# A transformer stack on one core: fewer depthwise taps on TensorE in seven groups and more in the last, and another order of loads and turns at the start

## Chip, cores, metric

One Trainium2 chip, one core. The metric is the device time of one execution in microseconds (us), the median over runs of the same kernel.

## What is computed

Input x is 256 tokens by 2048 channels in fp32. Two blocks follow each other; the part that matters here is the head of the first:

```python
h = rmsnorm(x, norm1_g)
u = h @ w_in + b_in                      # 2048 -> 4096
val, gate = split(u); u = val * sigmoid(gate)
u = causal_dwconv(u, dw) + dw_b          # 31 taps per channel
u = silu(layernorm(u, ln_g, ln_b))
x = x + (u @ w_out + b_out)
```

After it come a squared-ReLU MLP, a second block (projection, pooling, sparse attention, output projection) and a layer that gathers rows of two tables for 16 chosen experts per head.

## The kernel before, in words

Channels lie on partitions: 16 tiles of 128 channels by 256 tokens. Every dense product is made in fp32 accuracy from rounded parts: ACT rounds a piece of weights from `raw` into `w_hi` (`round_sub`, L781), POOL forms `w_lo` = raw - w_hi (L372), and PE sums hi*hi, hi*lo and lo*hi (L453 to L455). A group is 512 output columns in four PSUM banks; it has eight sub-steps of 256 input channels, and each sub-step is 24 matmuls of 256 columns. SP loads `raw` in four chunks of 1 MB per group, a new one when the two sub-steps of its slot have passed POOL. Semaphores set all order between engines; each engine runs its own list in order.

**The opening.** SP issues the identity table, x in four column parts (`xnat`), eleven small vectors (`vrow`), `rb`, the 31 rows of depthwise weights (`dwn`, L319: 31 partitions of 8 KB) and then the first four chunks of convolution weights (L295). ACT squares x with row sums (L821), takes a root, DVE scales x to `xsc` (L1196). PE turns the vectors (L482, L483), then the depthwise rows (L488), then x to channels (`to_channels`, L498, eight rounds over four PSUM tiles `misc`). ACT copies the turned vectors and depthwise rows (`VT`, `dwT`), rounds the first three sub-steps of weights, the third of which is in the second chunk, and then writes the high part of the activations `A` (L833). DVE multiplies by the gain (L1208) and writes the low part of `A` (`low_pair`, L1201), in turn with it, pair by pair. Group 0 of the product starts behind all eight rounds of `to_channels`. When it is over PE turns the unscaled x and makes eight bias rows (L515); DVE's convolution starts when ACT has copied these (`brow_ok`).

**The convolution.** Groups 0 to 7 each make two channel tiles of val and two of gate; the gate columns come first (`swap`). Per group ACT makes two sigmoids (L840) and the diagonals of the depthwise weights for TensorE (`diag`, L847). DVE forms val*gate in a padded row (`upad`, L1224), then goes through the taps that TensorE doesn't take, 27 per channel tile, one instruction each (L1233, L1239), and adds TensorE's partial sum (L1243). TensorE takes 4 taps per tile as matmuls with diagonal weights (`taps`, L526); `taps(g - 1)` stands in group g after its first sub-step. Behind the loop stand `taps(7)`, the means over channels (`column_means` over Z, 16 tiles, L471), and, when ACT has squared the centred Z, the same over T (the variance). Then root, reciprocal, silu and the output product.

On ACT, `ahead(g, ...)` rounds sub-steps 3 to 7 of group g and 0 to 2 of group g + 1; `gates(g)` comes behind it.

Of the kernel before, what the change touches and what calls it, by code (L numbers as in the profile page):

```python
# [25 lines left out]
P = 128  # L26
# [3 lines left out]
KT = D // P  # L30
# [3 lines left out]
PE_TAPS = 4  # L34
CONV_STEPS = 2 * (TAPS - PE_TAPS + 1)
LN_EPS, RMS_EPS = 1e-5, 1e-6
# [36 lines left out]
def build(nc, a, out):  # L73
    with ExitStack() as ctx:
# [4 lines left out]
        def at(name, offset, shape, dtype=F32):  # L79
            return nc.alloc_sbuf_tensor_at(name, [shape[0], *shape[1:]], dtype, offset=offset)  # L80
# [44 lines left out]
        diag = at("diag", o_z + 53 * KB, [P, 2, PE_TAPS, P])  # L125
# [166 lines left out]
        def _(sp):  # L292
# [13 lines left out]
            for c in range(4):  # L306
# [3 lines left out]
            VEC = (("norm1_g", V_N1), ("norm2_g", V_N2), ("final_g", V_FIN), ("cc_b_in", V_BV), ("cc_dw_b", V_DWB),  # L310
                   ("cc_ln_g", V_LNG), ("cc_ln_b", V_LNB), ("cc_b_out", V_BOUT), ("ln1_g", V_L1G),
                   ("ln1_b", V_L1B), ("pool_scale", V_PSC))
            for name, col in VEC:
                v = a[name].rearrange("(r c) -> r c", c=P) if name == "final_g" else a[name][0].rearrange("(r c) -> r c", c=P)
                sp.dma_start(vrow[col % P:col % P + v.shape[0], col // P, :], v).then_inc(
                    consts_in, 16)
            sp.dma_start(rb[:], a["rel_bias"]).then_inc(rows_in, 16)
            sp.wait_ge(pads_xeps_ok, 1)
            sp.dma_start(dwn[0:TAPS, :], a["cc_dw"][0]).then_inc(rows_in, 16)  # L319
# [111 lines left out]
        def _(pe):  # L431
# [53 lines left out]
            pe.wait_ge(rows_in, 32)  # L485
            pe.wait_ge(pads_xeps_ok, 1)
            for k in range(KT):
                last = nc.tensor.transpose(bank[1][:, 32 * k:32 * k + 32], dwn[:, k * P:(k + 1) * P], ident[0:32, 0:32])  # L488
            last.then_inc(vt_ps, 1)
# [12 lines left out]
            to_channels(xsc, x_ps, n_out["rms1"], 2)  # L502
            pe.wait_ge(vt_ok, 2)
            swap = (2, 3, 0, 1)
            groups(A_hi, A_lo, G_IN, 1, n_op["rms1"], order=swap)
            pe.wait_ge(n_out["rms1"], KT)
# [11 lines left out]
            def taps(g):  # L518

                pe.wait_ge(brow_ok, HEADS)  # L520
                pe.wait_ge(diag_ok, g * (2 * PE_TAPS) + 2 * PE_TAPS)
                for i in range(2):
                    pe.wait_ge(bank_free[2 + i], g + 2)
                    pe.wait_ge(conv_step, g * CONV_STEPS + (i + 1))
                    for j in range(PE_TAPS):
                        last = nc.tensor.matmul(misc[2 + i][:, 0:TOK], diag[:, i, j, :], upad[:, i, j:j + TOK],  # L526
                                                start=(j == 0), stop=(j == PE_TAPS - 1))
                    last.then_inc(taps_ps, 1)
# [3 lines left out]
            taps(7)  # L532
            pe.wait_ge(bank_free[0], 9)
            column_means(bank[0], Z, lambda k: pe.wait_ge(conv_step, CONV_STEPS * (k // 2 + 1)), n_mean["lnc"])
# [235 lines left out]
        def _(act):  # L770
# [46 lines left out]

            for c in range(4):
# [12 lines left out]
            for r in range(8):  # L831
                act.wait_ge(n_out["rms1"], 2 * r + 2)
                nc.scalar.copy(A_hi[:, 2 * r:2 * r + 2, :], T[:, 2 * r:2 * r + 2, :]).then_inc(n_hi["rms1"], 1)  # L833

            def gates(g):
# [9 lines left out]
                for i in range(2):  # L845
                    for j in range(PE_TAPS):
                        nc.scalar.activation(diag[:, i, j, :], ident, ACT.Copy,  # L847
                                             scale=dwT[:, bass.ds(2 * g + i, 1), j:j + 1].rearrange("p o j -> p (o j)")
                                             ).then_inc(diag_ok, 1)

            ahead(0, 32, 64)
# [13 lines left out]
            ahead(7, 8 * 32, landed(8))  # L865
            gates(7)
# [272 lines left out]
        def _(dve):  # L1139
# [57 lines left out]
            dve.wait_ge(vt_ok, 2)  # L1197
# [20 lines left out]

            dve.wait_ge(brow_ok, HEADS)
            with dve.Fori(0, 8) as g:  # L1220
# [6 lines left out]
                for n in range(CONV_STEPS):  # L1227
                    j, i = n // 2 + PE_TAPS, n % 2
# [15 lines left out]
                dve.wait_ge(conv_step, g * CONV_STEPS + CONV_STEPS)  # L1244
# [439 lines left out]
```

## Time and profile before

| what | us |
|---|---|
| median of 3 runs | 2941.47 |
| lowest and highest run | 2940.84, 2953.98 |
| the profiled execution | 2955.0 |
| its span on the core | 2953.2 |
| PE busy | 2190.2 (74%) |
| DVE busy | 1965.0 (67%) |
| ACT busy | 1202.7 (41%) |
| POOL busy | 2128.3 (72%) |

Busy time is the time in which an engine has an instruction in work. The change touches only the first 320 us of the span or so, so shares of the whole span say little about it; the rows further down are from that stretch. "x16" of a PE line counts array passes: an fp32 matmul leaves two records, so the 8 matmuls of `taps` are x16.

### The profile page before, as it was taken

What the parts mean: (1) busy time and instruction counts of PE and PEld (TensorE: products, weight loads), DVE (VectorE), ACT (ScalarE), POOL (GpSimd) and SP (SyncE); (2) the same over time, 40 slices, a digit from 0 to 9 for tenths busy, and PEclk for the clock granted to TensorE, in tenths of its full rate; (3) what the DMA queues carried; (4) which work ended last, traced back from release to release, by engine and by line L of the source; (5) the groups of instructions that cost most, each with busy time, mean ns of one, the idle gap of its engine ahead of it and who ended that gap; (6) DMA issues with size and microseconds to landing.
All of it is one profiled execution on the core that took longest, in us unless ns stands there. A gap on an engine that the chain in (4) does not pass through costs nothing. (4 is left out here: it accounts for less than half of the span.)

```text
span 2953.2 us, 41971 instructions
## 1 busy us (share of the span) xinstructions
PE 2190.2 (74%) x12916; PEld 1944.7 (66%) x12916; DVE 1965.0 (67%) x3038; ACT 1202.7 (41%) x1938; POOL 2128.3 (72%) x1172
## 2 busy tenths in 40 slices
PE   5997899999999999999979300002330189999997
PEld 5997788888888888999869300001330168888885
DVE  2888322624426124374345999999999999888887
ACT  4443545454454544333434100005990054444443
POOL 3674588888888877577748587877878637777774
PEclk9998999999999999999989655555555599999998
DMA  5453355555555555354434699999999839999997
GB/s 178 157 163 99 121 193 183 187 185 188 185 184 189 182 168 178 129 196 147 160 112 157 247 396 383 407 365 378 399 395 412 321 107 339 333 323 324 316 323 258
DMA packets 231975, 713.74 MB, mean 242 GB/s; under 512 B 17417, under 2 KB 53825, under 8 KB 198721
## 3 DMA queue, kind: packets, MB, share of 16 engines
q1 hardware_dynamic: 168944, 364.43, 36.6%
q0 software_dynamic: 57344, 343.97, 30.0%
q10 hardware_dynamic: 5616, 4.46, 0.5%
q8 instruction: 37, 0.61, 0.1%
q14 instruction: 34, 0.28, 0.0%
HBM read 709.12 MB, written 3.67 MB: 241 GB/s over the span
## 5 line engine op out<-in xcount | busy, mean ns | idle before, releaser
L372 POOL TENSOR_TENSOR w_lo<-raw,w_hi 128x1024 fp32r<-128x1024 f32 x496 | 1203.1, 2442 | 434.3 <-ACT w_hi L781 432.5
L781 ACT CAST w_hi<-raw 128x1024 fp32r<-128x1024 f32 x496 | 516.2, 1050 | 720.3 <-PE bank L450 416.4
L388 POOL DMA_INDIRECT rows<-in_peer_u,ering x256 | 499.7, 1952 | 151.1 <-issue 70.1
L1517 DVE CUSTOM_DVE_ANT_0 rows<-rows,hnat 128x2048 f32<-128x2048 f32 x256 | 574.4, 2290 | 31.2 <-DMA rows<-in_peer_u,ering 19.3
L448 PE MATMUL bank<-B,w_hi 128*128 128x512 f32 x1280 | 455.3, 400 | 17.2 <-DVE B L1155 8.7
L448 PE MATMUL bank<-A,w_hi 128*128 128x512 f32 x1280 | 452.6, 399 | 0.3 <-POOL w_lo L372 0.3
L411 POOL DMA_INDIRECT vrows<-in_peer_v,vring x256 | 318.6, 1245 | 146.7 <-POOL vring L405 104.3
L453 PE MATMUL bank<-A,w_hi 128*128 128x256 f32 x1408 | 406.3, 289 | 15.2 <-DVE A L1155 9.1
L454 PE MATMUL bank<-A,w_hi 128*128 128x256 f32 x1408 | 402.8, 286 | 0.0
L455 PE MATMUL bank<-A,w_lo 128*128 128x256 f32 x1408 | 402.4, 286 | 0.0
L450 PE MATMUL bank<-B,w_lo 128*128 128x256 f32 x1280 | 360.2, 281 | 0.0
L1268 DVE TENSOR_TENSOR sq<-bank,T 128x256 f32<-128x256 f32 x128 | 54.3, 425 | 459.3 <-ACT T L888 459.1
L450 PE MATMUL bank<-A,w_lo 128*128 128x256 f32 x1280 | 359.4, 281 | 0.0
L715 PE MATMUL misc<-cst,coef 128*128 128x128 f32 x2 | 1.0, 476 | 480.8 <-DVE coef L1543 480.8
L715 PEld LDWEIGHTS misc<-cst,coef 128*128 128x128 f32 x2 | 0.4, 183 | 481.9 <-DVE coef L1543 481.9
L1076 ACT CAST v_hi<-v_raw 128x1024 fp32r<-128x1024 f32 (+1 forms) x256 | 206.8, 808 | 254.0 <-PE bank L761 180.0
L448 PEld LDWEIGHTS bank<-B,w_hi 128*128 128x128 f32 x1280 | 241.9, 189 | 79.1 <-POOL w_lo L372 10.8
L453 PEld LDWEIGHTS bank<-A,w_hi 128*128 128x128 f32 x1408 | 274.8, 195 | 18.5 <-DVE A L1155 9.5
L448 PEld LDWEIGHTS bank<-A,w_hi 128*128 128x128 f32 x1280 | 240.5, 188 | 60.6 <-POOL w_lo L372 0.6
L454 PEld LDWEIGHTS bank<-A,w_hi 128*128 128x128 f32 x1408 | 274.6, 195 | 0.3
L455 PEld LDWEIGHTS bank<-A,w_lo 128*128 128x128 f32 x1408 | 274.7, 195 | 0.0
L1564 DVE SCALAR_TENSOR_TENSOR rest<-vrows,coef,rest 128x576 f32<-128x576 f32 x256 | 209.1, 817 | 57.3 <-DMA vrows<-in_peer_v,vring 42.7
(240 smaller groups left out, 4107.1 us busy)
## 6 DMA issues: line engine op xcount, KB each, us to landing
raw<-in_mlp_w SPq DMA_DIRECT2D x128, 1024.0 KB, 5.1
v_raw<-in_peer_v SPq DMA_DIRECT2D x128, 736.0 KB, 6.4
raw<-in_w_in SPq DMA_DIRECT2D x40, 1024.0 KB, 5.1
raw<-in_cc_w_in SPq DMA_DIRECT2D x64, 512.0 KB, 4.8
raw<-in_cc_w_out SPq DMA_DIRECT2D x16, 1024.0 KB, 5.0
raw<-in_w_out SPq DMA_DIRECT2D x16, 1024.0 KB, 5.0
raw<-in_peer_wq SPq DMA_DIRECT2D x16, 1024.0 KB, 5.0
rows<-in_peer_u,ering POOLq DMA_INDIRECT x256, 9.4
```

Source lines behind the costliest of these rows:

```text
L372: nc.gpsimd.tensor_tensor(w_lo[:, s % 4], raw[:, s // 2, 2 * (s % 2):2 * (s % 2) + 2, :], w_hi[:, s % 4].bitcast(F32), ALU.subtract).then_ ...
L388: pool.indirect_dma_start(rows[:, j, :], None, table, bass.IndirectOffsetOnAxis(ering[:, half, j:j + 1], 0)).then_inc(row_in[j], 16)
L411: pool.indirect_dma_start(vrows[:, j, :], None, a["peer_v"][0], bass.IndirectOffsetOnAxis(vring[:, u, j % 2:j % 2 + 1], 0), element_offset ...
L448: nc.tensor.matmul(bank[m][:].rearrange("p (s t) -> p s t", s=2), wh, both[:, :, kt, :], start=(kt == 0), stop=False)
L450: last = nc.tensor.matmul(bank[m][:, TOK:2 * TOK], wl, hi[:, kt, :], start=False, stop=(kt == KT - 1))
L453: nc.tensor.matmul(dst, wh, hi[:, kt, :], start=(kt == 0), stop=False)
L454: nc.tensor.matmul(dst, wh, lo[:, kt, :], start=False, stop=False)
L455: last = nc.tensor.matmul(dst, wl, hi[:, kt, :], start=False, stop=(kt == KT - 1))
L781: nc.scalar.copy(w_hi[:, s % 4], raw[:, s // 2, 2 * (s % 2):2 * (s % 2) + 2, :]).then_inc(hi_done, 1)
L1076: nc.scalar.copy(v_hi[u % 2][:, cols], v_raw[:, u, cols]).then_inc(vhi_ok, 1)
L1517: V.tensor_tensor_reduce(out=rows[:, j, :], in0=rows[:, j, :], in1=hnat[:, t, :], scale=1.0, scalar=0.0, op0=ALU.mult, op1=ALU.add, accum_ ...
L1564: V.scalar_tensor_tensor(rest[:, t, :], vrows[:, j, :], coef[:, t, bass.ds((R - t * rounds) * RING + j, 1)], rest[:, t, :], ALU.mult, ALU. ...
```

## The change

1. `PE_TAPS` goes from 4 to 2 for groups 0 to 6, and group 7 takes `LAST_TAPS` = 11 on TensorE. DVE takes 29 and 20 taps per tile in their place. DVE's loop over eight groups becomes a loop over seven and a copy for the last. ACT makes the nine further diagonals of each tile of the last group between `ahead(7)` and `gates(7)`.
2. The eleven vectors, `rb` and `dwn` are issued by ACT ahead of its squares, no longer by SP ahead of the first weight chunks.
3. PE turns the depthwise rows no longer ahead of x but in group 0 ahead of its seventh sub-step (`hooks={6: turn_taps}`), into `misc[3]`; ACT copies them in the middle of `ahead(0)`, and DVE waits for them ahead of the convolution.

```diff
-PE_TAPS = 4
+PE_TAPS, LAST_TAPS = 2, 11
 CONV_STEPS = 2 * (TAPS - PE_TAPS + 1)
+LAST_STEPS = 2 * (TAPS - LAST_TAPS + 1)
...
 # SP
-            for name, col in VEC:
...
-                sp.dma_start(vrow[...], v).then_inc(consts_in, 16)
-            sp.dma_start(rb[:], a["rel_bias"]).then_inc(rows_in, 16)
-            sp.wait_ge(pads_xeps_ok, 1)
-            sp.dma_start(dwn[0:TAPS, :], a["cc_dw"][0]).then_inc(rows_in, 16)
...
 # PE
-            pe.wait_ge(rows_in, 32)
-            pe.wait_ge(pads_xeps_ok, 1)
-            for k in range(KT):
-                last = nc.tensor.transpose(bank[1][:, 32 * k:32 * k + 32], dwn[:, k * P:(k + 1) * P], ident[0:32, 0:32])
-            last.then_inc(vt_ps, 1)
+            def turn_taps():
+
+                pe.wait_ge(rows_in, 32)
+                pe.wait_ge(pads_xeps_ok, 1)
+                pe.wait_ge(n_out["rms1"], KT)
+                for k in range(KT):
+                    last = nc.tensor.transpose(misc[3][:, 32 * k:32 * k + 32], dwn[:, k * P:(k + 1) * P], ident[0:32, 0:32])
+                last.then_inc(vt_ps, 1)
...
             to_channels(xsc, x_ps, n_out["rms1"], 2)
+            pe.wait_ge(vt_ok, 1)
+            swap = (2, 3, 0, 1)
+            groups(A_hi, A_lo, G_IN, 1, n_op["rms1"], order=swap, hooks={6: turn_taps})
             pe.wait_ge(vt_ok, 2)
-            swap = (2, 3, 0, 1)
-            groups(A_hi, A_lo, G_IN, 1, n_op["rms1"], order=swap)
-            pe.wait_ge(n_out["rms1"], KT)
             to_channels(xnat, x_ps, x_ok, 1)
...
-            def taps(g):
+            def taps(g, n=PE_TAPS):
...
-                    for j in range(PE_TAPS):
+                    for j in range(n):
...
-            taps(7)
+            taps(7, LAST_TAPS)
...
 # ACT
+            for name, col in VEC:
...
+                act.dma_start(vrow[...], v).then_inc(consts_in, 16)
+            act.dma_start(rb[:], a["rel_bias"]).then_inc(rows_in, 16)
+            act.wait_ge(pads_xeps_ok, 1)
+            act.dma_start(dwn[0:TAPS, :], a["cc_dw"][0]).then_inc(rows_in, 16)
...
-            act.wait_ge(vt_ps, 2)
+            act.wait_ge(vt_ps, 1)
             nc.scalar.copy(VT[:], bank[0][:, 0:V_END]).then_inc(vt_ok, 1)
-            nc.scalar.copy(dwT[:], bank[1][:].rearrange("p (k j) -> p k j", j=32)).then_inc(vt_ok, 1)
...
+            def taps_in():
+
+                act.wait_ge(vt_ps, 2)
+                nc.scalar.copy(dwT[:], misc[3][:].rearrange("p (k j) -> p k j", j=32)).then_inc(vt_ok, 1)
+
+            ahead(0, 32, 64, middle=taps_in)
+            act.wait_ge(vt_ok, 2)
             gates(0)
...
             ahead(7, 8 * 32, landed(8))
+            tap_diagonals(7, range(PE_TAPS, LAST_TAPS))
             gates(7)
...
 # DVE
-            dve.wait_ge(vt_ok, 2)
+            dve.wait_ge(vt_ok, 1)
...
+            dve.wait_ge(vt_ok, 2)
             dve.wait_ge(brow_ok, HEADS)
...
+            with dve.Fori(0, 7) as g:
+                convolve(g, PE_TAPS, CONV_STEPS)
+            convolve(7, LAST_TAPS, LAST_STEPS)
```

## Rows read from the trace of the kernel before

**Rows 1.** Stages: span, PE, PEld, DVE, ACT, POOL busy (count), PE clock, DMA share, GB/s
```profile
37.00:61.00 24.00, 24.00 (x194) 24.00 (x193) 6.83 (x15) 11.97 (x15) 17.33 (x8) 0.95 0.46 142
...
77.00:264.00 187.00, 186.95 (x1456) 183.74 (x1456) 160.83 (x407) 79.22 (x123) 133.42 (x56) 0.99 0.51 161
264.00:289.00 25.00, 11.81 (x48) 9.43 (x48) 22.41 (x57) 1.80 (x7) 0.68 (x1) 0.78 0.10 36
```

**Rows 2.** Timeline of SP's queue, opening: start, length, queue, line, DMA, count
```profile
3.21 1.35 SPq L315 DMA_DIRECT2D vrow<-in_norm_g  x2
...
9.48 0.27 SPq L319 DMA_DIRECT2D dwn<-in_cc_dw  x1
9.80 17.91 SPq L295 DMA_DIRECT2D raw<-in_cc_w_in  x8
```

**Rows 3.** A stretch of 4 us in the opening, columns as in rows 1
```profile
16.00:20.00 4.00, 0.00 (x0) 0.00 (x0) 0.19 (x1) 0.00 (x0) 0.00 (x0) 1.00 0.06 27
```

**Rows 4.** Timeline of PE, opening
```profile
23.88 1.91 PE L488 MATMUL bank<-cst,dwn 32*128 32x32 f32 x16 [10.48 <-DMA dwn<-in_cc_dw]
...
25.72 4.40 PE L498 MATMUL misc<-cst,xsc 128*128 128x128 f32 x24
...
37.23 0.56 PE L453 MATMUL bank<-A,w_hi 128*128 128x256 f32 x1
```

**Rows 5.** Timeline of ACT, opening
```profile
5.64 0.63 ACT L821 ACTIVATE T<-xnat 128x512 f32<-128x512 f32 x1 [3.60 <-DMA xnat<-in_x]
...
29.07 1.04 ACT L781 CAST w_hi<-raw 128x1024 fp32r<-128x1024 f32 x1 [0.56 <-DMA raw<-in_cc_w_in]
30.02 1.13 ACT L833 CAST A<-T 128x512 fp32r<-128x512 f32 x2
```

**Rows 6.** Timeline of DVE and POOL, opening
```profile
13.71 2.48 DVE L1196 TENSOR_SCALAR xsc<-xnat,xstat 128x2048 f32<-128x2048 f32 x2
...
27.65 7.42 POOL L372 TENSOR_TENSOR w_lo<-raw,w_hi 128x1024 fp32r<-128x1024 f32 x3 [27.18 <-ACT w_hi L781]
...
33.57 2.05 DVE L1201 TENSOR_TENSOR A<-T,A 128x512 fp32r<-128x512 f32 x1
...
36.33 0.68 DVE L1201 TENSOR_TENSOR A<-T,A 128x512 fp32r<-128x512 f32 x1
```

**Rows 7.** Timeline of one convolution group (tiles of group 6, taps inside group 7)
```profile
236.99 1.10 DVE L1224 SCALAR_TENSOR_TENSOR upad<-bank,VT,sig 128x256 f32<-128x256 f32 x2 [3.47 <-PE bank L455]
...
238.91 19.67 DVE L1239 SCALAR_TENSOR_TENSOR misc<-upad,dwT,misc 128x256 f32<-128x256 f32 x50
...
240.06 3.33 PEld L526 LDWEIGHTS misc<-upad,diag 128*128 128x128 f32 x16
...
263.49 1.10 DVE L1224 SCALAR_TENSOR_TENSOR upad<-bank,VT,sig 128x256 f32<-128x256 f32 x2 [3.47 <-PE bank L455]
```

**Rows 8.** Waits from 77 to 264 us: in total, times, longest
```profile
DVE upad L1224 <- PE bank L455: 24.4, 7, 3.6
```

**Rows 9.** Timeline of ACT at the end of group 7
```profile
261.17 1.05 ACT L781 CAST w_hi<-raw 128x1024 fp32r<-128x1024 f32 x1 [1.83 <-PE bank L455]
262.12 1.02 ACT L840 ACTIVATE sig<-bank,VT 128x256 f32<-128x256 f32 x2
263.04 2.43 ACT L847 ACTIVATE diag<-cst,dwT 128x128 f32<-128x128 f32 x8
```

**Rows 10.** Timeline of PE behind group 7: means of Z, variance
```profile
269.10 6.21 PE L471 MATMUL bank<-Z,cst 128*128 128x256 f32 x28
286.56 2.07 PE L471 MATMUL bank<-Z,cst 128*128 128x256 f32 x4 [11.26 <-DVE Z L1243]
291.45 9.01 PE L471 MATMUL misc<-T,cst 128*128 128x256 f32 x32 [2.81 <-ACT T L800]
```

**Rows 11.** Two stretches of that time, columns as in rows 1
```profile
290.00:295.00 5.00, 3.55 (x8) 2.86 (x9) 3.71 (x4) 4.41 (x5) 0.00 (x0) 0.50 0.00 0
295.00:300.00 5.00, 5.00 (x24) 4.41 (x23) 0.00 (x0) 1.10 (x1) 0.00 (x0) 0.98 0.00 0
```

More of the change, by code:

```diff
@@ L124, in build @@
         sig = at("sig", o_z + 51 * KB, [P, 2, TOK])
-        diag = at("diag", o_z + 53 * KB, [P, 2, PE_TAPS, P])
+        diag = at("diag", o_z + 53 * KB, [P, 2, LAST_TAPS, P])
         relu = at("relu", o_z + 48 * KB, [P, 4, TOK])
@@ L516, in _ @@
                                  start=True, stop=True).then_inc(brow_ps, 1)
-            def taps(g):
+            def taps(g, n=PE_TAPS):
                 pe.wait_ge(brow_ok, HEADS)
-                pe.wait_ge(diag_ok, g * (2 * PE_TAPS) + 2 * PE_TAPS)
+                pe.wait_ge(diag_ok, g * (2 * PE_TAPS) + 2 * n)
                 for i in range(2):
@@ L524, in taps @@
                     pe.wait_ge(conv_step, g * CONV_STEPS + (i + 1))
-                    for j in range(PE_TAPS):
+                    for j in range(n):
                         last = nc.tensor.matmul(misc[2 + i][:, 0:TOK], diag[:, i, j, :], upad[:, i, j:j + TOK],
-                                                start=(j == 0), stop=(j == PE_TAPS - 1))
+                                                start=(j == 0), stop=(j == n - 1))
                     last.then_inc(taps_ps, 1)
@@ L531, in _ @@
                 group(A_hi, A_lo, g, n_op["rms1"], 0, 1, swap, {1: lambda: taps(g - 1)})
-            taps(7)
+            taps(7, LAST_TAPS)
             pe.wait_ge(bank_free[0], 9)
-            column_means(bank[0], Z, lambda k: pe.wait_ge(conv_step, CONV_STEPS * (k // 2 + 1)), n_mean["lnc"])
+            column_means(bank[0], Z, lambda k: pe.wait_ge(conv_step, CONV_STEPS * (k // 2 + 1) if k < 14 else 7 * CONV_STEPS + LAST_STEPS),
+                         n_mean["lnc"])
             column_means(misc[1], T, lambda k: pe.wait_ge(n_sq["lnc"], k // 4 + 1), n_var["lnc"])
@@ L815, in rms_tiles @@
                     nc.scalar.activation(xsq[:, m, :], X[:, k, :], ACT.Square).then_inc(n_sq[n], 1)
+            VEC = (("norm1_g", V_N1), ("norm2_g", V_N2), ("final_g", V_FIN), ("cc_b_in", V_BV), ("cc_dw_b", V_DWB),
+                   ("cc_ln_g", V_LNG), ("cc_ln_b", V_LNB), ("cc_b_out", V_BOUT), ("ln1_g", V_L1G),
+                   ("ln1_b", V_L1B), ("pool_scale", V_PSC))
+            for name, col in VEC:
+                v = a[name].rearrange("(r c) -> r c", c=P) if name == "final_g" else a[name][0].rearrange("(r c) -> r c", c=P)
+                act.dma_start(vrow[col % P:col % P + v.shape[0], col // P, :], v).then_inc(
+                    consts_in, 16)
+            act.dma_start(rb[:], a["rel_bias"]).then_inc(rows_in, 16)
+            act.wait_ge(pads_xeps_ok, 1)
+            act.dma_start(dwn[0:TAPS, :], a["cc_dw"][0]).then_inc(rows_in, 16)
             for c in range(4):
@@ L833, in _, with tap_diagonals @@
                 nc.scalar.copy(A_hi[:, 2 * r:2 * r + 2, :], T[:, 2 * r:2 * r + 2, :]).then_inc(n_hi["rms1"], 1)
+            def tap_diagonals(g, taps):
+                for i in range(2):
+                    for j in taps:
+                        nc.scalar.activation(diag[:, i, j, :], ident, ACT.Copy,
+                                             scale=dwT[:, bass.ds(2 * g + i, 1), j:j + 1].rearrange("p o j -> p (o j)")
+                                             ).then_inc(diag_ok, 1)
             def gates(g):
@@ L844, in gates @@
                     act.sem_inc(passed, 1)
[L845 to L851, printed above, removed]
+                tap_diagonals(g, range(PE_TAPS))
+            def taps_in():
[3 more added lines that the diff above has]
+            act.wait_ge(vt_ok, 2)
             gates(0)
@@ L1217, in tap, with convolve @@
                 return dwT[:, bass.ds(2 * g + i, 1), j:j + 1].rearrange("p o j -> p (o j)")
+            dve.wait_ge(vt_ok, 2)
             dve.wait_ge(brow_ok, HEADS)
-            with dve.Fori(0, 8) as g:
+            def convolve(g, first, steps):
                 for i in range(2):
@@ L1226, in _ @@
                                            ).then_inc(bank_free[2 + i], 1)
-                for n in range(CONV_STEPS):
-                    j, i = n // 2 + PE_TAPS, n % 2
+                for n in range(steps):
+                    j, i = n // 2 + first, n % 2
                     z = Z[:, bass.ds(2 * g + i, 1), :].rearrange("p o t -> p (o t)")
@@ L1243, in _ @@
                         V.tensor_tensor(z, z, misc[2 + i][:, 0:TOK], ALU.add).then_inc(conv_step, 1)
-                dve.wait_ge(conv_step, g * CONV_STEPS + CONV_STEPS)
+                dve.wait_ge(conv_step, g * CONV_STEPS + steps)
+            with dve.Fori(0, 7) as g:
+                convolve(g, PE_TAPS, CONV_STEPS)
+            convolve(7, LAST_TAPS, LAST_STEPS)
             centre("lnc", Z)
```

6 lines of the change are left out of this document (removed).

## The prediction

> **What bounds the kernel now.** The change ends at about 317 us of a span of 2953.2 us, so I read that stretch alone: first the table by stages, then the timelines of the opening, of one convolution group and of the end of group 7. What follows depends on it in order, so a us won there should be a us won at the end.
>
> From 77 to 264 us PE is busy 186.95 of 187 us at full clock, and from 37 to 61 us all of the time; DVE isn't (160.83 of 187) [rows 1]. The waits say the same: DVE waits for PE's banks once per group, seven times, 24.4 us in total [rows 8]. So the seven groups of the loop are PE's, and DVE has 3.47 us to spare in each period of 263.49 - 236.99 = 26.50 us [rows 7]. Behind the groups it is the other way round: PE has 11.26 us of idle time until DVE's last tiles come [rows 10].
>
> In the opening the last thing to come is a transfer. SP issues the depthwise rows at 9.48 us [rows 2]; PE gets them at 23.88 after 10.48 us of waiting [rows 4]. From 16 to 20 us the DMA share is 0.06, one of sixteen engines, at 27 GB/s [rows 3]: 31 rows of 8 KB, 254 kB, go through one DMA engine, which takes 254 / 27 = 9.4 us, and the first weight chunks queue up behind them there (SP's eight issues take 17.91 us [rows 2]). x has been scaled since 13.71 + 2.48 = 16.19 us [rows 6], but PE turns it only at 25.72, behind the depthwise rows [rows 4]. ACT's third rounding waits for the second chunk until 29.07, and only then it writes A, at 30.02 [rows 5]. Group 0 begins at 37.2 [rows 4].
>
> **Part 1, taps out of seven groups.** The 8 tap matmuls of a group take 3.33 us of PE [rows 7]. Half of them go: 1.66 us times 7 (taps(0) to taps(6), all inside PE's loop) = 11.6 us. DVE gets four steps more per group, at 19.67 / 50 = 0.39 us each [rows 7], 1.57 us. Its idle time was 3.47; it becomes 3.47 - 1.57 - 1.66 = 0.24 us. So PE stays the bound, barely; a step of DVE that is late by less than about 1 us is still covered, since PE's taps stand behind a first sub-step of a group. ACT makes 4 diagonals fewer per group, and POOL's 133.42 us of 187 [rows 1] become 133 of 175: neither decides. **-11.6**; if DVE is the bound after all, by up to 0.5 us a group, -8.
>
> **Part 2, the last group.** ACT's rounding at 261.17 ends at 262.2 and the sigmoids follow at 262.12 in a pipeline [rows 9]. Now 18 diagonals come between, at 2.43 / 8 = 0.304 us [rows 9], 5.5 us: sigmoids at 267.6 (1.02 us for both), and DVE, which waits for them ahead of its `upad`, starts at about 268.2 in place of 263.49, 4.7 us later. It has 14 steps fewer, 14 times 0.39 = 5.5 us. DVE is done 0.8 us earlier. PE's 22 tap matmuls are 44 passes of 3.33 / 16 = 0.208 us, 9.2 us from about 269.9 on (267.6 + 1.0 + 4 times 0.304, when the last four diagonals are ready), to 279.1. The 28 passes of means over Z take 6.21 us [rows 10] and now end at 285.3, just ahead of DVE's last tile at 285.7. So TensorE's larger share is hidden at full clock, with nothing to spare.
>
> **The clock at the end.** Before, PE idles 11.26 us, and its last four passes over Z take 2.07 us, 0.52 each, against 0.22 each of the 28 ahead [rows 10]; the variance begins at a granted clock of 0.50 (1.2 GHz of 2.4), which is back at 0.98 from 295 us on [rows 11], and its 32 passes take 9.01 us where 0.22 each would make 7.1. After, PE works nearly through up to the means, so those passes run at 2.4 GHz: 1.2 us less and 1.9 us less. Against this PE now stands idle for 6 us ahead of taps(7) in place of a short wait, and the clock may be low when they start. If half of the first 5 us or so of taps is lost, 2.5 us, the means end at 288.7, as before (288.6). I take that: 0 at the means, **-2.0** at the variance. Ends: -4 with no low clock, -1 with a longer one.
>
> **Part 3, the opening.** ACT's 13 issues cost what SP's did, 9.75 - 3.21 = 6.5 us [rows 2]; an estimate from their begin at 0.8 us puts their end at 7.3. ACT's first square was at 5.64 [rows 5], so squares, root and xsc are some 1.7 us later, 17.9 us. PE no longer waits for the depthwise rows, so this decides nothing as long as A waits for the second chunk. The depthwise rows are issued at about 7.3 in place of 9.48, 2.2 us earlier. The one engine that carries them still has the same bytes ahead of the second chunk. That chunk came 29.07 - 23.88 = 5.2 us after the depthwise rows; with them at 21.7 it lands at 26.9, 2.2 us earlier. The first chunk is then there before, POOL has its first two pieces behind it sooner, and the second low part of A, 2.05 us beside POOL's 7.42 us, takes 0.68 as the later ones do [rows 6]: 1.4 us. Group 0 starts 3.6 us earlier. In it PE turns the depthwise rows, 1.91 us [rows 4], now on the path, since group 0 has no idle time [rows 1]: +1.9. ACT's copy of them (as a write of A, 1.13 / 2 = 0.6 us [rows 5]) stands ahead of roundings for group 1, which have the 16 us of other PE work up to 77 us as cover. Sum **-1.7**. The ends: if x is held up (below) the start gains nothing, +1.9 to +3; if the chunks pass the depthwise rows, x decides: it can be turned at 17.9, before it was at 25.7 with group 0 at 37.2, 11.5 later, and some 2.1 of these were ACT's wait for the chunk; so group 0 starts at 27.3: -9.9 + 1.9 = -8.
>
> **Sum.** -11.6 - 2.0 - 1.7 = -15.3 us. The profiled execution of 2955.0 would be 2939.7. It lies 13.5 us over the median of the runs, 2941.47, from which I subtract the same 15.3: 2926.2. A measurement can tell about 0.5% from no change, 14.7 us: the forecast lies at this bound.
>
> **Rivals.**
>
> *The chunks pass the depthwise rows.* On a queue of their own the 31 rows needn't stop SP's queue; for it speaks that fifteen engines were idle from 16 to 20 us [rows 3]; against it, that a chunk has landed only when the shared engine's part has. Opening -8 in place of -1.7: -21.6, 2919.9 us. Chance 0.2.
>
> *x is held up.* The depthwise rows now start while x is on its way. If the shared engine serves them first, x's last quarter comes 9.4 us later, xsc is ready at 25.6 and PE turns x when it did before. Opening +1.9: -11.7, 2929.8. The Trainium skill, same page, section "Queues, rings and completion order", says that an engine takes its queues in turn, a whole packet of descriptors at a time; by this x's last quarter waits for one or two packets of 8 KB rows, so this rule is for the rival. Chance 0.2.
>
> *DVE becomes the bound.* 0.24 us per group is little; with a wake-up or a slower step it is gone. For it: that number. Against: a step takes 0.39 us in all groups. 7 times 0.5: -11.8, 2929.7. Chance 0.1.
>
> *Slower: TensorE's low clock holds from the idle 6 us ahead of taps(7) through the variance.* 44 passes at 0.42 = 18.5, then 32 at 0.43 = 13.8: means at 302.2 against 288.6, and the variance, 32 more at 0.43, ends 18 us later than before. -11.6 - 1.7 + 18 = +4.7: 2946.2. It is slower than before from the point where the low clock lasts over some 25 us of PE's work. Against: the clock came back at about 295 us, 4 us into the variance [rows 10, 11]. Chance 0.05.
>
> *The change doesn't do what it says* (taps not on PE's path): excluded by 186.95 of 187 us busy [rows 1].
>
> **How the numbers follow.** The forecast as summed has 0.45, with an own range of 2922 to 2931, about 0.55 of it past the bound of 2926.8. With 0.2 for the second case and a little of the others, faster by over 0.5% is 0.5; the held-up x, the late DVE and the other part of the forecast are within 0.5%, 0.46; slower by over 0.5% needs more than the low clock alone, 0.04. The range takes in the first three rivals and the ends of the opening: 2916 to 2934.
>
> **What would show it.** Tap records x8 of about 1.7 us in groups 1 to 7; the period of `upad` 24.8 us, DVE's wait 0.2 us or so; PE still busy all through. At the end sigmoids 5.5 us behind the last rounding, the last passes over Z at 0.22 us. In the opening the wait of ACT for the second chunk ending near 27 us, and group 0 near 33.6. It would be wrong if PE waits inside its loop, if the low clock lies over the means and the variance, or if PE waits for x.

## The result, and the profile after

The kernel after takes 2942.89 us (median of 20 runs, 2932.94 to 2957.93), the one before 2951.27 us (20 runs, 2940.84 to 2962.52): ratio 0.9968, interval 0.9955 to 0.9981, 0.3% less. The medians lie 8.4 us apart, the means 8.8. That is within 0.5%, and the time lies above the forecast's range. The profiled execution after took 2935.98 us (span 2934.2), 19.0 less than the one profiled before (span 2953.2). Both differences are true, and they don't agree: most of this text is about why.

I mark as the *head* all that lies ahead of DVE's first reading of a bank of the output product: 332.72 us before. In the profile after, the timeline has it here:

```profile
316.48 0.42 DVE L1280 TENSOR_TENSOR X<-bank,X 128x256 f32<-128x256 f32 x1 [14.62 <-PE bank L441]
```

The head is 16.2 us shorter where 15.3 were forecast. The stages after (columns as in [rows 1]):

```profile
16.00:20.00 4.00, 1.69 (x8) 1.69 (x9) 2.71 (x4) 0.00 (x0) 0.00 (x0) 1.00 0.07 29
37.00:61.00 24.00, 24.00 (x195) 23.83 (x194) 4.83 (x10) 11.04 (x13) 15.20 (x7) 0.93 0.43 134
77.00:249.00 172.00, 171.88 (x1379) 169.73 (x1379) 167.56 (x428) 69.16 (x92) 132.25 (x56) 1.00 0.54 172
249.00:274.00 25.00, 19.48 (x90) 16.73 (x88) 19.19 (x50) 7.04 (x24) 2.36 (x1) 0.93 0.12 42
```

**The opening**, timeline of ACT, PE, SP and DVE after:

```profile
3.21 22.57 SPq L296 DMA_DIRECT2D raw<-in_cc_w_in  x8
7.39 0.30 ACTq L822 DMA_DIRECT2D dwn<-in_cc_dw  x1
9.02 0.63 ACT L826 ACTIVATE T<-xnat 128x512 f32<-128x512 f32 x1
...
18.31 5.31 PE L492 MATMUL misc<-cst,xsc 128*128 128x128 f32 x24 [6.31 <-DVE xsc L1211]
24.55 1.99 ACT L776 CAST w_hi<-raw 128x1024 fp32r<-128x1024 f32 x2 [8.81 <-DMA raw<-in_cc_w_in]
27.05 1.04 ACT L776 CAST w_hi<-raw 128x1024 fp32r<-128x1024 f32 x1 [0.51 <-DMA raw<-in_cc_w_in]
28.00 1.13 ACT L837 CAST A<-T 128x512 fp32r<-128x512 f32 x2
...
35.23 0.56 PE L444 MATMUL bank<-A,w_hi 128*128 128x256 f32 x1
...
54.98 1.18 PE L482 MATMUL misc<-cst,dwn 32*128 32x32 f32 x16
...
75.75 0.88 DVE L1242 SCALAR_TENSOR_TENSOR upad<-bank,VT,sig 128x256 f32<-128x256 f32 x2 [33.84 <-ACT brow L873]
```

ACT's squares of x follow its table load with no wait for a transfer, and PE turns x at 18.31 us; before it did at 25.72 [rows 4]. So x isn't held up. But the casts still wait for the chunks of weights: the third comes at 27.05 (29.07 before [rows 5]), and A, group 0 and the first `upad` are each some 2 us earlier, 28.00, 35.23 and 75.75. The DMA share from 16 to 20 us is 0.07 (0.06 before [rows 3]): still one engine of sixteen. SP now begins to issue the chunks at 3.21 us, 6.6 us earlier than before [rows 2], and they come only 2.0 us earlier.

**A group**, timelines of DVE and of weight loads (x8 are four tap matmuls):

```profile
201.46 0.88 DVE L1242 SCALAR_TENSOR_TENSOR upad<-bank,VT,sig 128x256 f32<-128x256 f32 x2 [0.70 <-DVE Z L1261]
...
226.51 0.88 DVE L1242 SCALAR_TENSOR_TENSOR upad<-bank,VT,sig 128x256 f32<-128x256 f32 x2 [0.70 <-DVE Z L1261]
228.20 21.24 DVE L1257 SCALAR_TENSOR_TENSOR misc<-upad,dwT,misc 128x256 f32<-128x256 f32 x54
```

```profile
228.47 1.61 PEld L520 LDWEIGHTS misc<-upad,diag 128*128 128x128 f32 x8
```

And the waits of 70 to 250 us (line, releaser: us in total, times, longest):

```profile
DVE upad L1242 <- DVE Z L1261: 4.3, 6, 0.8
...
PEld bank L444 <- DVE upad L1242: 0.7, 3, 0.2
```

The period is 226.51 - 201.46 = 25.05 us, before 26.50 [rows 7]. DVE no longer waits for PE's banks (24.4 us in total before [rows 8]): it waits for itself at the turn of its loop, and PE for DVE, three times, 0.7 us.

**The end of group 7**, timelines:

```profile
247.84 1.05 ACT L776 CAST w_hi<-raw 128x1024 fp32r<-128x1024 f32 x1 [1.83 <-PE bank L446]
248.79 5.36 ACT L843 ACTIVATE diag<-cst,dwT 128x128 f32<-128x128 f32 x18
254.06 0.81 ACT L852 ACTIVATE sig<-bank,VT 128x256 f32<-128x256 f32 x2
254.63 0.88 DVE L1242 SCALAR_TENSOR_TENSOR upad<-bank,VT,sig 128x256 f32<-128x256 f32 x2 [3.75 <-ACT sig L852]
256.14 11.11 PE L520 MATMUL misc<-upad,diag 128*128 128x256 f32 x44 [5.52 <-ACT diag L843]
267.09 7.07 PE L462 MATMUL bank<-Z,cst 128*128 128x256 f32 x32
...
277.04 7.17 PE L462 MATMUL misc<-T,cst 128*128 128x256 f32 x32 [2.88 <-ACT T L795]
```

Diagonals, a late sigmoid, 44 passes, then the means with no gap: PE has no 11.26 us of idle time any more [rows 10], and the variance takes 7.17 us in place of 9.01. The second of these is partly luck. The same kernel in its next profiled execution:

```profile
277.88 8.70 PE L462 MATMUL misc<-T,cst 128*128 128x256 f32 x32 [2.88 <-ACT T L795]
```

There the granted clock was 0.76 from 275 to 280 us, where it was 1.00 in the execution above. In a third execution the variance took 8.74 us; before, 8.94 and 9.70 in the two other executions.

**Behind the head** the same instructions stand as before, and their time is another. In us, from the traces of three executions of either kernel (the first is the profile shown, the others come from the runs below); *gathers* is the time from the first gather of expert rows to the last:

| | before | | | after | | |
|---|---|---|---|---|---|---|
| head | 332.7 | 331.7 | 333.8 | 316.5 | 318.7 | 319.4 |
| head to the first gather | 1314.4 | 1314.4 | 1314.7 | 1298.9 | 1312.2 | 1314.1 |
| gathers | 1275.6 | 1277.4 | 1276.8 | 1288.5 | 1285.4 | 1281.9 |
| span | 2953.2 | 2953.3 | 2954.9 | 2934.2 | 2947.1 | 2946.0 |

The profile shown of after had luck in the middle (15.5 us less than before, which neither of the two others had) and lost 13 us in the gathers. The two other executions show what the runs show: 14 us won, 5 to 9 of them given back behind 1600 us.

### The profile page after: what moved, and what is told of

The parts are those of the page before. It is cut to its first block and busy times, and to the rows that moved or that the text cites. A ratio compares the mean times of both kernels' runs of the same rounds, so it can differ in the third digit from the quotient of the medians.

```text
span 2934.2 us, 41834 instructions
## 1 busy us (share of the span) xinstructions
PE 2168.3 (74%) x12888; PEld 1935.5 (66%) x12888; DVE 1985.0 (68%) x3052; ACT 1198.1 (41%) x1924; POOL 2140.9 (73%) x1172
## 5 line engine op out<-in xcount | busy, mean ns | idle before, releaser
L379 POOL DMA_INDIRECT rows<-in_peer_u,ering x256 | 504.7, 1972 | 150.8 <-issue 70.1
L439 PE MATMUL bank<-A,w_hi 128*128 128x512 f32 x1280 | 444.3, 392 | 0.0
L402 POOL DMA_INDIRECT vrows<-in_peer_v,vring x256 | 326.5, 1276 | 146.8 <-POOL vring L396 104.3
```

Source lines behind the costliest of these rows:

```text
L379: pool.indirect_dma_start(rows[:, j, :], None, table, bass.IndirectOffsetOnAxis(ering[:, half, j:j + 1], 0)).then_inc(row_in[j], 16)
L402: pool.indirect_dma_start(vrows[:, j, :], None, a["peer_v"][0], bass.IndirectOffsetOnAxis(vring[:, u, j % 2:j % 2 + 1], 0), element_offset ...
L439: nc.tensor.matmul(bank[m][:].rearrange("p (s t) -> p s t", s=2), wh, both[:, :, kt, :], start=(kt == 0), stop=False)
```

## The experiments

The expectations name theories by letters. A: the gain in the head is real, and the rest of the span varies from execution to execution by itself. B: what stands behind the head is fixed, and the changed kernel is slower there. C: the cut loop moves the code of DVE's later loops, and that costs the gathers some 9 us (C': any shift of the code does it). D: it is something else, or chance. E and F, for the plain loads: the gathers give the gain back, or it is lost elsewhere.

**Both kernels again**, two runs with no edit.

> The kernel before once more, to see how much of the 19.0 us between the two profiled spans is the change. Theory A (the gain of the first 317 us is real and about 16 us, and the rest of the span varies from execution to execution by itself): the first output product's first read-out comes at 332.7 +- 1 us again, and the later stages differ from the first profile by several us either way, above all between the first gather (1647.2) and the end. Theory B (what comes after 317 us is fixed, and the changed kernel is slower there): the first gather at 1647 +- 2 and the end at 2953 +- 2 again. Time ratio 1.000.

> The changed kernel once more. Theory A: first read-out at 316.5 +- 1, then the MLP groups at 22.17 us in this profile may as well be 22.6 as in the kernel before. Theory B: the 0.43 us per MLP group belong to the changed kernel and the gathers are slower by 10 us again (first gather at 1615, 689 us of expert dots). Time ratio 0.995 to 0.998.

Measured: before 1.0004 (0.9984 to 1.0024), after 0.9971 (0.9953 to 0.999). The middle of the execution has two paces. Windows of 700 to 900 us, in the order before, after as first profiled, after again:

```profile
700.00:900.00 200.00, 200.00 (x1134) 173.40 (x1133) 81.19 (x103) 95.05 (x135) 172.16 (x71) 1.00 0.56 186
```

```profile
700.00:900.00 200.00, 200.00 (x1156) 176.34 (x1155) 84.13 (x110) 98.02 (x141) 175.45 (x73) 1.00 0.58 189
```

```profile
700.00:900.00 200.00, 200.00 (x1134) 173.36 (x1133) 83.60 (x108) 96.63 (x139) 171.43 (x72) 1.00 0.57 187
```

PE is busy for all 200 us at a granted clock of 1.00 in each, and does 1134 or 1156 passes in them, 1.9% more. The second and third are the same kernel, so within one kernel this is chance: theory A holds for the middle, while the gathers, 1285.4 us, were slower again, as B has it. Over the 30 groups of the MLP the pace is worth some 12 us in one execution. Whether both kernels have the quick pace equally often is not shown: of all the executions profiled here it stands in 8 of the 10 with 11 or 9 taps in the last group, and in 1 of the 10 others.

**The taps alone**, with the opening of before.

```diff
-PE_TAPS = 4
+PE_TAPS, LAST_TAPS = 2, 11
...
+            with dve.Fori(0, 7) as g:
+                convolve(g, PE_TAPS, CONV_STEPS)
+            convolve(7, LAST_TAPS, LAST_STEPS)
```

> Only the split of the taps (2 and 11); opening as before. Theory A: local gain up to the first read-out 14 us (8 groups' worth of PE work less DVE's new bound, and the clock at the end), with the opening's 2 us missing: first read-out at 318.5. The time follows as far as noise lets it: ratio 0.995. Theory B: 10 us or less at the end, ratio 0.997 to 1.000.

Measured 0.996 (0.9937 to 0.9983), head 319.5 us: nearly all of the gain, though the opening is that of before.

**The opening alone**: the kernel after with four taps everywhere.

```diff
-PE_TAPS, LAST_TAPS = 2, 11
+PE_TAPS, LAST_TAPS = 4, 4
```

> Only the opening (vectors and depthwise rows issued by ACT, depthwise rows turned in group 0), with 4 taps in all eight groups. Both theories: first read-out at about 330.7, 2 us earlier than before (second chunk 2 us earlier, 1.2 us of turns in group 0 now on PE's path, clock of the bias rows either way). Ratio 0.999 to 1.000.

Measured 1.0015 (0.9996 to 1.0033), head 333.5 us. Group 0 began at 34.33 us, 2.9 earlier, but the first `upad` only 0.3 earlier, at 77.5, and the gathers took 1287.4 us, 11 more than before. What was left in this kernel with nothing to do with transfers was DVE's loop, cut in seven and one.

**The cut loop alone**: before, with only that.

```diff
-            with dve.Fori(0, 8) as g:
+            def convolve(g):
...
+            with dve.Fori(0, 7) as g:
+                convolve(g)
+            convolve(7)
```

> The kernel before, with nothing changed but DVE's convolution loop of eight groups cut into a loop of seven and a copy of the eighth group (58 more DVE instructions in the program, the same work). In the four profiles of kernels with that copy the stretch from the first gather to the last takes 1283 to 1288 us, in the two without it 1276 to 1277. Theory C (the copy moves the code of DVE's later loops, and that costs the gather stages about 9 us): first read-out at 332 as before, that stretch about 1286, ratio 1.002 to 1.003. Theory D (the gather stages depend on something else, such as the state that earlier stages leave, or on chance): the stretch stays at 1277, ratio 1.000.

Measured 1.0033 (1.0014 to 1.0052): slower, by 9.2 us in the means of the runs, with a head of 332.4 us, as before, and gathers of 1286.1, which fits C. Its interval lies above 1, but the kernel before came out at 1.0014 on the same chip (further down), so the runs alone don't separate the two.

**The opening with one loop**: the kernel of the opening alone, with `Fori(0, 8)` and no cut.

> The opening of the change with 4 taps in all groups and one DVE loop over eight groups. Theory C: the gather stretch is back at 1277, the ratio 1.000, where the kernel with the opening and the copy had 1.0015. Theory D with the opening as its cause: 1287 again and 1.0015.

Measured 1.0 (0.9979 to 1.0022), head 329.9 us, gathers 1281.5: between the 1277 of C and the 1287 of D.

**Two taps with one loop**, and no larger share in group 7.

```diff
-PE_TAPS = 4
+PE_TAPS = 2
```

> Only PE_TAPS = 2, in all eight groups, in one DVE loop; opening as before. Local: seven periods shorter by 1.6 us each, 11 us; the last group's DVE work 1.6 us longer, with sigmoids where they were; no more continuous work of PE at the end, so the low clock at the means and the variance as before. First read-out at 332.3 - 11 + 1.6 = 323. Theory C: gather stretch 1277 and the whole 9 us at the end, ratio 0.997. Theory D: 1277 or 1287, not tied to the copy.

Measured 0.9999 (0.9975 to 1.0022), head 325.0 us, 7.7 less, gathers 1284.1, 7.5 more. There is no cut loop here, so C, which had 1277, is wrong or not all of it. The head shows what the last group is for: without `LAST_TAPS` DVE ends its 58 steps late, PE idles 14.93 us and the granted clock is 0.50 from 270 to 285 us, so that the variance takes 9.47 us:

```profile
278.40 2.07 PE L471 MATMUL bank<-Z,cst 128*128 128x256 f32 x4 [14.93 <-DVE Z L1243]
283.28 9.47 PE L471 MATMUL misc<-T,cst 128*128 128x256 f32 x32 [2.81 <-ACT T L800]
```

**Before, once more**, on the chip of the last three.

> The kernel before, a third profile, as a control of the stage times: first read-out 332 +- 1, gather stretch 1277 +- 3 if that stretch is a property of the program, and anything from 1275 to 1288 if it is chance. Ratio 1.000.

Measured 1.0014 (0.9995 to 1.0034): equal kernels come out up to 0.15% apart.

**Instructions put ahead of DVE's convolution.** The cut loop adds 58 instructions to DVE's text ahead of everything later. Small writes of a tile that isn't in use yet move the later code as far, with no other change; DVE waits there anyway ([33.84 <-ACT brow L873] above).

```diff
+            for i in range(58):
+                V.memset(rstd[:, i:i + 1], 0.0)
             dve.wait_ge(brow_ok, HEADS)
```

> The kernel before with 58 memsets of one column (128x1) on DVE ahead of its wait for the bias rows, in the 34 us in which it stands idle: no work moves, only the code of DVE's later loops moves by the number of instructions that the copied group added. Theory C (place of DVE's code): gather stretch about 1284 to 1286 and the time from the last dot of one round to the first of the next 3.19 us, as with the copy, in place of 3.10; first read-out 332. Theory D (the copy itself, its work, or chance): 1277 and 3.10. Time by C +8 us, by D 0.

> The same with one memset in place of 58. The three kernels that differ from the one before in any way at all have a longer gather stretch (1281 to 1288), the three executions of the kernel before 1276 to 1277. Theory C': any shift of the code does it, so one instruction gives 1281 or more. Theory D: 1277.

Measured with 58: 1.0011 (0.9986 to 1.0035), gathers 1279.9, where C had 1284 to 1286; with one: 0.9993 (0.9973 to 1.0014), gathers 1277.7, where C' had 1281 or more. Both miss. The same with 200, on the kernel after:

> The changed kernel with 200 such memsets in DVE's idle time (0.06 to 0.1 us each, 12 to 20 us of 34). Theory C: the gather stretch takes another value than 1285 to 1288, possibly that of before, 1277 (then 8 us less than the changed kernel, 2936). Theory D: 1285 to 1288 again. First read-out at 317 to 319 by both.

Measured 0.9961 (0.9936 to 0.9986), gathers 1281.3.

What the place of the code does can be read off the expert dots. DVE makes eight in a round and then branches back; the rounds stand in five loops of several rounds each, and three of one or two. Timelines of one such edge, first before, then the opening alone:

```profile
2091.88 2.29 DVE L1517 CUSTOM_DVE_ANT_0 rows<-rows,hnat 128x2048 f32<-128x2048 f32 x1
2094.09 0.08 DVE L1517 DVE_READ_ACCUMULATOR2_ANT dring<- 128x1 f32 x1
2094.35 0.17 DVE L1521 TENSOR_SCALAR dots<-dring 128x8 f32 x1 [0.17 <-DVE dring L1517]
2094.99 2.29 DVE L1517 CUSTOM_DVE_ANT_0 rows<-rows,hnat 128x2048 f32<-128x2048 f32 x1 [0.47 <-DVE dots L1521]
```

```profile
2093.24 2.29 DVE L1539 CUSTOM_DVE_ANT_0 rows<-rows,hnat 128x2048 f32<-128x2048 f32 x1
2095.45 0.08 DVE L1539 DVE_READ_ACCUMULATOR2_ANT dring<- 128x1 f32 x1
2095.70 0.17 DVE L1543 TENSOR_SCALAR dots<-dring 128x8 f32 x1 [0.17 <-DVE dring L1539]
2096.54 2.29 DVE L1539 CUSTOM_DVE_ANT_0 rows<-rows,hnat 128x2048 f32<-128x2048 f32 x1 [0.67 <-DVE dots L1543]
```

From the last dot of a round to the first of the next: 94.99 - 91.88 = 3.11 us, and 96.54 - 93.24 = 3.30. Medians of these edges in us, for each of the five loops:

| kernel | loop 1 | 2 | 3 | 4 | 5 |
|---|---|---|---|---|---|
| before (three executions) | 3.06 | 3.17 | 3.06 | 3.10 | 3.09 |
| two taps, one loop | 3.05 | 3.15 | 3.06 | 3.10 | 3.09 |
| 58 writes | 3.06 | 3.05 | 3.16 | 3.23 | 3.10 |
| cut loop only | 3.09 | 3.05 | 3.18 | 3.23 | 3.10 |
| after (first execution) | 3.09 | 3.05 | 3.17 | 3.22 | 3.09 |
| opening only | 3.05 | 3.06 | 3.30 | 3.30 | 3.10 |
| after, 200 writes (two) | 3.05 | 3.18 | 3.06 | 3.10 | 3.10 |

So a loop's turn costs up to 0.24 us more or less by where its code lies. But no place is good for all loops: in the kernel before the second loop is the slow one, after the third and fourth. The sum counts, and it hardly differs. It is cleanest where DVE doesn't wait for rows, in the two kernels with plain loads (below): over all 31 edges 158.1 us before and 158.7 after. The kernel with 58 writes has the loops of the kernel after, and gathers only 3.3 us longer than before. So the place of DVE's code explains well under 1 us of the 8.7 by which the gathers are longer.

The time from the last gather for the dots to the first for the values, which the expectations name, is no mark of the code's place either: the same kernel, after with 200 writes, had 15.8 us in one execution and 18.2 in the other.

**Sigmoids first**: what does the late sigmoid cost?

```diff
+            gates(7)
             tap_diagonals(7, range(PE_TAPS, LAST_TAPS))
-            gates(7)
```

> The changed kernel with ACT's sigmoids of the last group ahead of the 18 further diagonals. If the delay of 4.7 us that I worked out for DVE's last group is real, its padded row is written at 4 to 5 us after ACT's last rounding in place of 7, and DVE's last sum comes 4.7 us earlier; PE's 22 tap matmuls, which need all diagonals, end where they did, so the means gain at most 1 to 2 us: they become PE's. First read-out 1 to 2 us earlier than 316.5 to 318.7. Time: no difference that can be told.

Measured 0.9969 (0.9947 to 0.9992), head 318.4 us. `upad` stands at 250.82 us, 3.8 earlier, and yet:

```profile
256.00 11.69 PE L520 MATMUL misc<-upad,diag 128*128 128x256 f32 x44 [5.71 <-ACT diag L843]
267.52 7.07 PE L462 MATMUL bank<-Z,cst 128*128 128x256 f32 x32
```

PE starts when the diagonals are there, at the same time as after. The late sigmoid is hidden; diagonals, passes and means are the chain. The variance took 8.62 us here.

**Plain loads for the gathers**, in both kernels. The 512 gathers become loads of fixed rows of the same size, so the experts' share of the output is another. If the gathers give the gain back, these kernels keep it.

```diff
-                            pool.indirect_dma_start(rows[:, j, :], None, table,
-                                                    bass.IndirectOffsetOnAxis(ering[:, half, j:j + 1], 0)
-                                                    ).then_inc(row_in[j], 16)
+                            pool.dma_start(rows[:, j, :], table[j * P:(j + 1) * P, :]).then_inc(row_in[j], 16)
...
-                    pool.indirect_dma_start(vrows[:, j, :], None, a["peer_v"][0],
-                                            bass.IndirectOffsetOnAxis(vring[:, u, j % 2:j % 2 + 1], 0),
-                                            element_offset=DENSE).then_inc(row_in[j], 16)
+                    pool.dma_start(vrows[:, j, :], a["peer_v"][0][j * P:(j + 1) * P, DENSE:D]).then_inc(row_in[j], 16)
```

> The kernel before with the 512 gathers of expert rows replaced by plain loads of the same sizes at fixed addresses (what it computes behind the expert choice is another thing). It is the partner of the next run; its time is shorter by what POOL's descriptor work and scattered rows cost. First read-out 332, gather stretch shorter, and the same within 1 us from execution to execution if the addresses are what varies. The spread of its 12 times is then only that of the MLP groups (0 to 12 us).

> The changed kernel with the same plain loads. Theory E (the gathers give back about 6 us): its mean time is 14 to 16 us below that of e13. Theory F (the difference is lost elsewhere, or the timed runs differ from the profiled ones ahead of the gathers): 9 us below again.

Measured: before 2915.65 us (six runs, 2914.0 to 2919.18), after 2900.51 us (2888.24, 2901.41, 2899.61, 2887.44, 2901.84, 2901.76). From DVE's first dot to its last use of such rows both take the same, 1224.2 and 1224.1 us. After has two kinds of runs 13 us apart, the size of one MLP at the other pace; its profiled execution (span 2886.4) has the quick one:

```profile
700.00:900.00 200.00, 200.00 (x1157) 174.83 (x1155) 86.40 (x109) 97.80 (x141) 175.63 (x73) 1.00 0.58 189
```

All six of before belong to the slow pace, by its profile (1135 passes there) and by their spread. The four slow ones of after have a median of 2901.6: 14.1 us less than before, with heads 332.6 - 317.7 = 14.9 us apart. Without gathers the gain arrives nearly whole: for E. It rests on four runs against six, sorted by their pace.

**After again, sigmoids first with nine taps, and either with 200 writes.** The last group's chain is shortened where it was found to be bound:

```diff
-PE_TAPS, LAST_TAPS = 2, 11
+PE_TAPS, LAST_TAPS = 2, 9
...
+            gates(7)
             tap_diagonals(7, range(PE_TAPS, LAST_TAPS))
-            gates(7)
```

> The changed kernel, a third profile. If its gather stretch is longer by something of this program, 1285 to 1288 again and DVE's round-to-round time 3.14 to 3.18; if by chance, anything from 1276 on. Ratio to the kernel before 0.997.

> The changed kernel with the sigmoids first and 9 taps of the last group on TensorE in place of 11: 14 further diagonals, 4.3 us, and 36 passes, 7.5 us, so PE's means end about 3 us earlier than with 11 (1.2 of diagonals, 1.7 of passes), while DVE has 4 steps more, 1.6 us, and is at the limit together with PE. First read-out at 315 to 316.5 where the changed kernel has 316.5 to 318.7. Time 2 us below the changed kernel's, which the runs can't tell; ratio 0.996.

> Sigmoids first, 9 taps in the last group, and 200 memsets of one column in DVE's idle time. By the place of the code: 15.7 to 15.8 us between the gathers of the dots and of the values (16.6 without the padding), 3.10 to 3.11 from round to round, gather stretch 1277 to 1281. First read-out 314.5 to 316.5. It should be the fastest version so far: about 3 us below the changed kernel locally and 2 to 5 in the gathers, ratio 0.994 to 0.996.

> The changed kernel with 200 memsets: 15.8 us and 3.11 us again by the place of the code, 18.2 and 3.14 to 3.18 if e11 was chance. Ratio 0.996.

Measured: after 0.9972 (0.995 to 0.9995); nine taps 0.9963 (0.9939 to 0.9988), with 200 writes 0.9959 (0.994 to 0.9978); after with 200 writes 0.9962 (0.9942 to 0.9982). The nine-tap kernel's means end 2.0 us earlier (265.08 + 7.07 against 267.09 + 7.07):

```profile
255.06 10.19 PE L520 MATMUL misc<-upad,diag 128*128 128x256 f32 x36 [4.54 <-ACT diag L843]
265.08 7.07 PE L462 MATMUL bank<-Z,cst 128*128 128x256 f32 x32
```

It has the shortest heads, 314.5 and 315.1 us, but the runs don't separate it from after.

**Side by side.** Differences from before in us: the head and the gathers from one profiled execution of each kernel (before: mean of its three, 332.7 and 1276.6; after: 318.2 and 1285.3), and the difference of the means of the timed runs, each uncertain by 2 to 3 us.

| kernel | head | gathers | sum | timed |
|---|---|---|---|---|
| after (three) | -14.6 | +8.7 | -5.9 | -8.8, -6.8, -8.7 |
| taps only | -13.3 | +6.7 | -6.6 | -11.1 |
| opening only | +0.8 | +10.8 | +11.6 | +6.2 |
| cut loop only | -0.3 | +9.4 | +9.1 | +9.2 |
| opening, one loop | -2.9 | +4.9 | +2.0 | +2.8 |
| two taps, one loop | -7.7 | +7.5 | -0.2 | +0.4 |
| 58 writes | -0.7 | +3.3 | +2.6 | +3.9 |
| 1 write | -1.0 | +1.1 | +0.1 | 0.0 |
| after, 200 writes (two) | -13.2 | +3.5 | -9.7 | -9.7, -10.8 |
| sigmoids first | -14.4 | +4.3 | -10.1 | -8.5 |
| nine taps (two) | -17.9 | +2.4 | -15.5 | -12.4, -12.1 |

The sum of two stretches of single traces follows the means of the timed runs within 5.4 us in every row, while the head alone misses by up to 9.5. The gathers of the kernel after differ by 6.6 us between its own three executions, so a single row says little; together they say that the gain in the head is there each time the taps are changed, and that most of the missing part lies in the gathers.

## Why the prediction was wrong

**Two steps failed**, the base and the way from the head to the end. The sum over the head was off by less than 1 us, though not in each of its parts. The time missed 2926.2 us by 16.7.

*The base*, 9.8 us of the 16.7. The forecast subtracts from 2941.47, the median of the three runs shown. The median of 20 runs, these three among them, is 2951.27. The profiled execution, 13.5 us over the median of three, was a hint that three runs weren't enough: runs of this kernel lie anywhere from 2940.84 to 2962.52, and the two paces of the MLP alone are worth some 12 us.

*The step from the head to the end*, most of the other 6.9 us (15.3 - 8.4): the sentence that a us won in the head "should be a us won at the end". The head came out nearly as summed, -16.2 us in the profile and -14.6 in the mean of three executions against -15.3. The end got 8.4 of it. The gathers behind 1600 us took 1282 to 1289 us in place of 1276 to 1277, and where they were replaced by plain loads, the gain arrived (14.1 of 14.9).

**Why the gathers take longer is open.** The place of DVE's code is a small part of it: it changes single loops by up to 0.24 us a turn, one way and the other, and in sum 0.6 us over 31 edges. That a turn depends on the place fits a rule of the Trainium skill, page "Runtime: NRT & Kernel Launch", section "Instruction fetch mechanics": instructions are refilled in blocks of 16 KiB, 256 instructions each, and a taken branch whose target isn't in the window must fetch its block first. The trace agrees so far as the time is that of the edge and depends on the place (3.10, 3.22 or 3.30 us in the fourth loop); no run shows the fetch itself. DVE waits for gathered rows more often, here before and after as profiled:

```profile
DVE rows L1517 <- DMA rows<-in_peer_u,ering: 19.3, 59, 1.7
```

```profile
DVE rows L1539 <- DMA rows<-in_peer_u,ering: 27.7, 72, 1.9
```

In the two other executions of each it was 20.8 and 19.5 us before, 22.9 and 23.5 after. A gather instruction of expert rows took POOL 1943 to 1960 ns on average before, and 1965 to 1972 after. But two taps with one loop, with DVE's loops as before, waits for rows as well (25.5 us, 78 times) and has gathers of 1284.1. What these share that before lacks, no experiment has told.

**The head by its parts**, in us, means of three executions of either kernel (first `upad`; from it to the end of the last rounding of group 7; from there to the end of the means; from there to the end of the variance):

| part | forecast | measured |
|---|---|---|
| opening (Part 3) | -1.7 | -1.8 |
| seven groups (Part 1) | -11.6 | -11.1 |
| last group up to the means (Part 2) | 0 | -0.6 |
| variance (clock) | -2.0 | -1.0 |

**Part 1**, 1.66 us a group, was a good price: the tap records are x8 and 1.61 us. But the sign of being wrong that the prediction names, PE waiting inside its loop, is there, if only with 0.7 us: DVE now goes at its own pace, 25.05 us. Its 3.47 us of idle time were not all spare. 0.70 us of waiting at the turn of its loop stay ([0.70 <-DVE Z L1261]), so what it had to give was 2.8 us, and 1.57 + 1.66 is more. It falls behind PE, which needs 26.50 - 1.66 = 24.84, by some 0.2 us a group. That costs next to nothing, since DVE's last group has to wait for the sigmoids anyway.

**Part 2** held in its mechanism. The sigmoids came 254.06 - 248.89 = 5.2 us behind the end of the last rounding (5.4 forecast), and DVE's start 4.5 us later (4.7). The 44 passes took 11.11, 11.85 and 11.93 us where 9.2 is full clock, so the low clock at their start cost 1.9 to 2.7 us (2.5 taken). The run with the sigmoids first shows that their delay costs nothing. The term that was sized too large is the variance: it was to take 7.1 us at full clock, and took 7.17, 8.70 and 8.74. The profile shown is the lucky one.

**Part 3** came to -1.8 where -1.7 was summed, by errors that cancel, which is luck. The second chunk came at 27.05 (26.9 forecast). POOL's first low parts began 25.67 us into the span, 2.0 us earlier like everything else and so no sooner than before for the writes of A; the low part of A still took 2.04 to 2.22 us, and the 1.4 us didn't come. Group 0 began at 35.23, 34.54 and 34.35 us (before 37.23, 36.68 and 36.71): 2.2 us earlier, not 3.6. In return turning the depthwise rows took 1.18 us in group 0 where 1.91 was taken, at a granted clock of 1.00 in both places; why it was the longer one before, no row tells. And the sum lacks a term: with two taps ACT makes fewer diagonals ahead of its copies of the turned x, and PE waits 0.35 us for them in place of 1.51, in every kernel with two taps. These 1.2 us belong to Part 1 and stand in the opening, so the new order of loads and turns itself gave only about 1 us. The eight bias rows behind it run partly at the low clock and took 7.1 to 9.2 us in the six executions of either kernel. With four taps in all groups the opening gained 0.3 us at the first `upad` with the cut loop and 3.3 with one loop: the bias rows took 9.65 us in the one and 6.71 in the other.

**The rivals.** The chunks didn't pass the depthwise rows: the DMA share was 0.07 from 16 to 20 us, and group 0 began at 35.23 us where that rival had 27.3. x wasn't held up: ACT's squares run back to back from 9.02. For the rule of the Trainium skill that I weighed there (page "DMA: Bandwidth & Descriptors", section "Queues, rings and completion order": an engine serves its queues in turn, a packet at a time) the trace is no hard test: x was issued by 3.2 us and its four transfers took 6.4 us each at the median (6.5 before), so they had landed some 2 us after the depthwise rows were issued at 7.39, and were not slowed. The delay that the rule allowed didn't come. The low clock didn't hold over means and variance: the granted clock was 0.93 from 249 to 274 us, and the means took 7.07 us in all three executions of after.

## What to carry

A sum of microseconds is worth what stands behind it: ask not only what bounds the stretch that is changed, but whether the stretches behind it keep their length, and read the same marks (here the head, the middle, the gathers) in several executions of both kernels. Where the profiled execution lies half a per cent from the median of a few runs, the base is as uncertain as the change. An edit that adds instructions moves all later code of its engine; test it by itself, with instructions that do nothing, before a loss is put down to the idea. And add up what a suspect costs over all its places: one median over all 31 edges (3.10 us before, 3.17 after at its middle value) looks like 2.2 us, where the sum is 0.6.

## What the runs showed of the hardware

- The same matmuls at a granted clock of 1.00, with PE never idle, run at two paces. The groups of instructions by form, 600 to 900 us, before and then after as first profiled (busy us, mean ns):

```profile
L448 PE MATMUL bank<-A,w_hi 128*128 128x512 f32 x471 | 166.5, 399 | 0.0
```

```profile
L439 PE MATMUL bank<-B,w_hi 128*128 128x512 f32 x452 | 156.8, 391 | 0.0
```

  The second run of after has 399 ns again. A group of the MLP takes 22.61 or 22.19 us by it, and this second run changed from the quick to the slow one in its course. Nothing in the traces tells why.
- The turn of one loop on DVE took 3.10, 3.22 or 3.30 us for the same instructions, by the code's place. 200 instructions put ahead of the kernel after brought this loop from 3.22 back to 3.10 us, and another from 3.05 to 3.18.
- A 31-row transfer on a queue of its own didn't let the chunks of SP's queue pass: SP began to issue them 6.6 us earlier (3.21 against 9.80), but the second one landed at 27.05 us, only 2.0 earlier, as much as the 31 rows were issued earlier (7.39 against 9.48). That these rows hold them on the one engine they share is the reading that fits; no run leaves the rows out.
- The same 32 passes of the variance took 7.17 us at a granted clock of 1.00, and 8.70 us in another execution of the same kernel, with 0.76 in their first stretch.
